# Prompt attention: twelve of a tile's 32 search counts by signs on ScalarE instead of seven

### What is the reference?

```python
def indexer_scores(qi, wi, ki):
    dots = jnp.einsum('bqhd,bkd->bqhk', qi, ki) * IDX_DIM ** -0.5
    return jnp.einsum('bqhk,bqh->bqk', jax.nn.relu(dots), wi * IDX_HEADS ** -0.5)

def select_topk(scores, admissible, k):
    vals, idx = lax.top_k(jnp.where(admissible, scores, -jnp.inf), k)
    return idx, jnp.isfinite(vals)
```

### What was edited?

For every searched tile but the first, the 32 counts are spread differently over the slots: 20 on VectorE and 12 on ScalarE, where there were 25 and 7. Slots 6, 10 and 14 of the tile before go from two counts on VectorE to one on each engine; slots 0 and 2 of the tile itself go from three on VectorE to two there and one on ScalarE. These five slots also carry relus.

```diff
         def searched(u):
             if u == FIRST_TOPK:
                 return [(0, 0), (0, 0), (4, 0), (2, 1)] + [(2, 0), (2, 1)] * 5 + [(0, 0), (0, 0)]
-            return [(2, 0), (1, 1)] + [(2, 0), (1, 1)] * 4 + [(3, 0), (2, 1)] * 2 + [(0, 0), (0, 0)]
+            return [(1, 1)] * 2 + [(2, 0), (1, 1), (1, 1), (1, 1)] * 2 + [(2, 1)] * 4 + [(0, 0), (0, 0)]
```

### What does the profiler show before the change?

The page is one execution under the profiler, slowest core; times in us unless marked ns, Lnnn a source line. Parts: engine busy times, 40 slices in busy tenths (PEclk is TensorE's granted clock), DMA queues, the critical chain, the costliest instruction groups (busy, mean ns, idle before and its releaser), DMA issues. The chain is left out here.

```text
span 4370.3 us, 59765 instructions
## 1 busy us (share of the span) xinstructions
PE 3835.0 (88%) x22300; PEld 3151.5 (72%) x22300; DVE 2460.2 (56%) x4725; ACT 1764.2 (40%) x2627; POOL 1090.8 (25%) x1047
## 2 busy tenths in 40 slices
PE   6999557888899988989787659799999999999997
PEld 5778434556566655556355448699999999999997
DVE  4333158988989998884245436533353443533533
ACT  3333235566666666665422111233332332332421
POOL 0222264545445545400667410000000000000000
PEclk9999768889999999989898869899999999999998
DMA  4333221000000000000767423444445345444442
GB/s 148 115 115 114 93 85 35 28 26 18 23 18 18 18 13 18 10 4 6 266 193 217 137 92 127 147 108 133 118 126 146 110 121 141 122 123 127 128 131 57
DMA packets 452072, 412.44 MB, mean 94 GB/s; under 512 B 25840, under 2 KB 404411, under 8 KB 451852
## 3 DMA queue, kind: packets, MB, share of 16 engines
q1 hardware_dynamic: 403460, 256.99, 20.7%
q0 software_dynamic: 48400, 152.64, 10.6%
HBM read 339.73 MB, written 69.69 MB: 94 GB/s over the span
## 5 line engine op out<-in xcount | busy, mean ns | idle before, releaser
L1650 PE MATMUL ff_ps<-ff_h_high,ff_w_high 128*128 128x412 f32 x1760 | 619.7, 352 | 25.4 <-DVE ff_w_low L1744 25.4
L1651 PE MATMUL ff_ps<-ff_h_low,ff_w_high 128*128 128x412 f32 x1760 | 615.7, 350 | 0.0
L1652 PE MATMUL ff_ps<-ff_h_high,ff_w_low 128*128 128x412 f32 x1760 | 613.1, 348 | 0.0
L507 DVE TENSOR_SCALAR_CACHE_REDUCE at_ties<-at_scores,at_cand 128x272 f32<-128x272 f32 (+14 forms) x376 | 536.1, 1426 | 9.8
L1744 DVE TENSOR_TENSOR ff_w_low<-ff_w_raw,ff_w_high 128x2048 fp32r<-128x2048 f32 (+1 forms) x150 | 375.6, 2504 | 189.3 <-ACT ff_w_high L1699 189.2
L1699 ACT ACTIVATE ff_w_high<-ff_w_raw 128x2048 fp32r<-128x2048 f32 (+1 forms) x150 | 311.6, 2077 | 360.1 <-PE ff_ps L1652 357.9
L1118 ACT ACTIVATE at_pT_sb<-tr 128x512 f32<-128x512 f32 x544 | 302.1, 592 | 261.6 <-PE tr L976 260.8
L1640 POOL DMA_DIRECT2D out_Y<-ff_y x20 | 10.6, 532 | 1542.2 <-DVE ff_y L1795 1542.2
L956 PE MATMUL S<-at_kbT,at_queries_b 73*128 73x512 f32 (+16 forms) x768 | 298.9, 526 | 74.3 <-DMA at_kbT<-dram_KTD 36.9
L1650 PEld LDWEIGHTS ff_ps<-ff_h_high,ff_w_high 128*128 128x128 f32 x1760 | 331.2, 188 | 28.1 <-issue 26.2
L976 PE MATMUL tr<-ident,at_probs 128*128 128x128 f32 x2176 | 318.7, 287 | 34.5 <-ACT at_pT_sb L1118 29.1
(11 more groups left out here) (381 smaller groups left out, 7483.1 us busy)
## 6 DMA issues: line engine op xcount, KB each, us to landing
ff_w_raw<-in_w_gate SPq DMA_DIRECT2D x110, 512.0 KB, 4.0
ff_w_raw<-in_w_up SPq DMA_DIRECT2D x110, 512.0 KB, 5.3
ff_w_raw<-in_w_down SPq DMA_DIRECT2D x80, 704.0 KB, 6.4
out_PN<-pn POOLq DMA_DIRECT2D x17, 1000.0 KB, 6.0
at_q_raw<-dram_QTA SPq DMA_DIRECT2D x124, 128.0 KB, 2.8
x_in<-in_x_rows SPq DMA_DIRECT2D x17, 512.0 KB, 3.5
dram_HN<-x_in POOLq DMA_DIRECT2D x17, 512.0 KB, 7.4
dram_QTA<-qaiT POOLq DMA_DIRECT2D x17, 512.0 KB, 5.1
```

The costliest lines, as they stand in the source:

```text
L507: return v.tensor_scalar(out, x, cand.bitcast(F32), 0.0, ALU.is_ge, ALU.add, accum_out=cnt)
L1650: pe.matmul(out, w_high[p][:, w], high, start=first, stop=False)
L1651: pe.matmul(out, w_high[p][:, w], low, start=False, stop=False)
L1652: return pe.matmul(out, w_low[p][:, w], high, start=False, stop=last)
```

### What were the times without the change?

| | |
|---|---|
| median of 3 runs | 4384.94 us (4369.16 to 4385.64) |
| profiled execution | 4372.0 us, span 4370.3 us |
| TensorE busy | 3835.0 us (88%) |
| VectorE busy | 2460.2 us (56%) |
| ScalarE busy | 1764.2 us (40%) |
| GpSimd busy | 1090.8 us (25%) |
| compare-and-add counts on VectorE (L507) | 376, 536.1 us, mean 1426 ns |

### What was predicted before the run?

In prompt attention no engine was taken to bound alone: TensorE and VectorE each busy about 0.9, ScalarE about 0.65. The terms 43 + 16 - 9 = 50 us gave 4335 us, range 4290 to 4375.

### Faster or slower?

The kernel now needs 0.57% less time.

| | before | after |
|---|---|---|
| median | 4379.89 us (8 runs, 4369.16 to 4385.64) | 4354.4 us (8 runs, 4348.16 to 4359.36) |
| ratio | | 0.9943, 95% interval 0.993 to 0.9956 |
| profiled execution | 4372.0 us, span 4370.3 us | 4350.69 us, span 4349.0 us |
| VectorE busy | 2460.2 us | 2360.4 us |
| ScalarE busy | 1764.2 us | 1852.1 us |

The kernel is faster by 25 us, 0.57%, where the prediction had 50. VectorE lost 99.8 us of work and ScalarE got 87.9 us, so only a quarter of what left VectorE shows in the time.

A forecast was written before the change was run, and what follows sets the result against it.

The forecast's parts named there:

- The loads: Prompt attention, 14 tiles: 70 counts take about 107 us off VectorE and put about 100 us on ScalarE.
- faster by over 0.5%: Whole kernel: the outcome given chance 0.75, against 0.16 for within 0.5% and 0.09 for slower.
- The term of 43 us: Slots that held three counts: 28 counts lie on the path, since VectorE has more work there than TensorE; 43 us gained.
- The three counts out of slots of two: Slots where TensorE is about as full as VectorE: a quarter of the counts' 64 us is gained, 16 us.
- the 9 us charged for ScalarE: Relu slots: signs come late, hold up the next slot's copies and may wait for the candidate; 9 us lost.
- The strongest way to the other side: Relu slots: 42 signs delay copies and score buffers, 1.5 us each, three-count slots return half; about 4427 us; slower 0.09.

### Why the gain was half the forecast, though the direction was right

**What was forecast.** The forecast was 4335 us (4290 to 4375), 50 us faster: 43 us from two counts a tile that leave VectorE's slots of three, 16 us from three counts that leave slots of two, less 9 us for ScalarE's new work. Measured were 4354.4 against 4379.89 us, ratio 0.9943 (0.993 to 0.9956), 25 us faster. The 43 us are 28 counts at 1.53 us; as printed, 28 x 1.5, they would be 42. The loads came out a little under the forecast: VectorE lost 99.8 us (107 forecast), ScalarE got 87.9 (100 forecast), and ScalarE's busy share of the stage went from 0.60 to 0.67 (0.65 to 0.75 forecast). The range held the time, and "faster by over 0.5%" came out narrowly, at 0.57%; the size was forecast at double. A tile of 128 queries has 16 slots, one per attention head, numbered 0 to 15; a sign is a count done by ScalarE.

**The main cause of the gain.** VectorE set the pace in slots 0 to 3 of a tile, where it had three, two, three and two counts to do. Moving only the two counts out of slots 0 and 2 made the kernel 35.6 us faster (4340.04 against 4375.62 us, ratio 0.9911, 0.9891 to 0.993), more than the full change. In the traces of before and after these four slots went from 403.8 to 369.9 us over 14 tiles. The term of 43 us was right in its mechanism; the 35.6 us are what is left of it after the cost of the two new signs, so how far the term itself is off isn't known from this run. With the counts on neither engine these slots fell by 38.7 us (403.8 to 365.1).

**What the forecast left out: the clock.** A third of the 33.9 us in these slots (11.2 us) is not waiting that ended but TensorE getting through the same matmuls in less time. Its granted clock there was 0.89 of full speed before and 0.92 after. In tile 13, before, TensorE was busy for 1.39 of 4 us and the granted clock of that stretch was 0.75, then 0.64 in the next 2 us; after, it was busy for 2.62 of 4 us at the same place and the clock stayed at 1.00. Over the whole stage TensorE was busy for 1291.3 us before and 1281.3 us after, so 10.0 of the 22.7 us by which the stage got shorter. The forecast had only waits in it.

**The three counts out of slots of two.** The forecast gave them a quarter of their 64 us, 16 us. Moved alone they gave nothing: 4380.23 against 4375.62 us, ratio 1.0008 (0.9996 to 1.002), though VectorE had 61 us less to do. VectorE spent that time waiting for TensorE's logits (109.5 to 172.0 us). With the five counts cut to 16 columns on VectorE, so on neither engine, slots 6 to 15 took 17.6 us less, close to the 16. That is partly luck, since 9.7 of the 17.6 us are TensorE being busy for less time, which the forecast did not reckon with. What ate the gain is the next term.

**The step that failed: the 9 us charged for ScalarE.** With the five counts on neither engine the kernel took 4323.88 us, 51.7 us below before (ratio 0.9872, 0.9846 to 0.9898), near the forecast's 43 + 16 = 59 us before that charge. The full change, at its ratio of 0.9943 to the same kernel before, stands at 4350.7 us beside it. So putting the counts on ScalarE cost about 27 us, three times the charge. Ratio beside ratio it is 31 us, which the intervals leave between 18 and 44 us, so at least double the charge. Of these about 22 us hang on the length of the signs: the full change with its new signs cut to 16 columns took 4328.37 us.

**How the length gets onto the path.** A sign stands last in its slot and so ahead of the next slot's copies of turned probabilities, on which TensorE waits. In slot 14 of tile 13 the exponential-to-exponential time was 4.28 us before, 5.99 us after, with TensorE idle for 1.63 us, and 4.39 us with the sign cut to 16 columns. There the copies' input was ready 0.32 us after the 1.90 us sign had begun, and waited 1.57 us for its end. ScalarE's busy share says nothing of this: it was 143.53 of 200 us in the stretch from 1500 to 1700 us. Over the whole stage TensorE's waits for these copies rose from 42.1 to 60.7 us, and ate most of what its waits for VectorE gave back (116.7 to 86.8 us). With the signs cut to 16 columns they were 42.2 us again. Of the 23.5 us by which the stage was shorter then (1481.6 to 1458.1), 6.9 us are TensorE being busy for less time (1281.3 to 1274.4).

**The strongest way to the other side** had that very mechanism, a sign in each relu slot that delays copies, priced at 1.5 us for each of the 42 signs, 63 us in all, with slots 0 to 3 giving only half. The mechanism showed, but at that price only in one tile: slots 14 and 15 together, which hold one new sign, got longer by 1.76 us in tile 13, by 0.94 us in tile 12, by 0.71 us in tile 11 and not at all in tile 8 (11.15 and 11.16 us). In tile 14, the widest, which has no relus in these slots, they got shorter (15.46 to 14.89 us). Slots 0 to 3 gave 33.9 of the 43 us, not half.

**What stays open.** The costs do not add exactly: 35.6 us won and 4.6 us lost would make 31 us, and the full change won 25. With short signs slots 0 to 3 are 10 us shorter and slots 6 to 15 are 18 us longer than with the counts on neither engine. In slots 6 to 15 TensorE is idle for about as long in both (43.9 and 42.8 us) and busy for 16.8 us more (680.1 and 663.3), at a granted clock of 0.94 against 0.97; why the clock fell more there wasn't tried. The split into stretches is from one trace of each kernel. Nor was a sign placed behind the next slot's copies.

### What carries over to other kernels?

When work is moved to an engine that is idle a third of the time, look at what stands behind it in that engine's order: if another engine is waiting for the next instruction, the moved work can cost up to its full length (here 1.71 us of a 1.90 us sign in the dearest slot, nothing in tile 8) however low the busy share is. Price a move slot by slot, not by the stage's mean: here two of five moves gave 35.6 us and the other three nothing, and leaving those three out gives a kernel some 11 to 14 us faster than the full change (4340.0 against 4350.7 us, the latter by its ratio, as the two did not run side by side). And look at the granted clock beside the waits: a wait that is shortened can also give back time in the matmuls behind it.

### What did the runs show of the hardware that was not expected?

A wait can cost TensorE more than its length. In tile 3 of the kernel after, TensorE waited 1.53 us for the copy behind a sign; three rows of windows there (window, its length, then busy us and instructions of TensorE, its weight loads, VectorE, ScalarE and GpSimd, then granted clock, DMA share, GB/s):

```profile
768.00:772.00 4.00, 2.47 (x18) 1.15 (x18) 3.63 (x13) 3.35 (x9) 3.28 (x3) 1.00 0.00 0
772.00:776.00 4.00, 4.00 (x14) 3.03 (x13) 2.27 (x9) 1.83 (x4) 2.88 (x2) 0.57 0.00 0
776.00:782.00 6.00, 5.67 (x44) 3.48 (x42) 5.46 (x18) 4.14 (x11) 2.77 (x2) 1.00 0.32 89
```

After 4 us with TensorE busy for 2.47 us, the granted clock was 0.57 of full speed for the next 4 us, which is mostly the lower of its two levels (1.2 and 2.4 GHz), and TensorE was busy for all of them. Before, the same place ran at 1.00 throughout, and its two slots took 6.49 us against 7.96 us after. It is not a single event. With only the counts out of slots 6, 10 and 14 moved, TensorE was busy for 2.60 of 4 us at the same place, and the clock was 0.50 for the next 4 us and 0.63 for the 6 us behind them. In tile 13 of the kernel before the clock fell in a stretch in which TensorE was busy for 1.39 of 4 us, and was 0.64 in the 2 us behind it.

These falls add up. TensorE's busy time for the same 7749 matmul records was 1291.3 us before, 1281.3 us after, 1273.6 us with only the counts of slots 0 and 2 moved and 1268.6 us with the five counts on neither engine. The mean granted clock of the whole program was 0.926 to 0.932 in 17 runs of before, 0.929 to 0.933 in the 8 of after, 0.933 to 0.935 in 6 runs with only the counts of slots 0 and 2 moved and 0.934 to 0.936 in 4 runs with the five counts on neither engine.

ScalarE's sign took 0.29 us for 16 columns (with the new signs cut short) and 1.69 us for 1680 (before), 0.84 ns a column. The Trainium skill ("ScalarE: Activation LUTs", section "Step-by-step: what each stage is for") gives one element a cycle per lane for every function, measured as 0.833 ns; these two rows agree with it.
